# Expert gate and up weights laid eight successive rows to a partition, with strided transposes of the gathered rows to match

### What does this kernel compute?

```python
D_MODEL, D_EXPERT, N_EXPERTS, TOP_K = 1024, 512, 16, 2
...
    t = n.reshape(bsz * s, d)
...
    for e in range(N_EXPERTS):
        hdn = jax.nn.silu(t @ w1[e]) * (t @ w3[e])      # w_exp_gate, w_exp_up: 1024 x 512
        out = out + gate[:, e:e + 1] * (hdn @ w2[e])    # w_exp_down: 512 x 1024
```

### What does the change do?

The 1024 rows of a gate or up weight matrix were laid out with row k·128 + p on partition p in chunk k; now row 8p + k lies there, so that a partition takes eight successive rows, 16 KB of memory in one piece where it took eight rows of 2 KB from eight places. The products sum over the same rows in another grouping, so the turned rows have to be grouped alike: block k of the turn now takes columns k, k + 8, k + 16, ... of the gathered rows instead of 128 successive ones. The operand of the weight load in a turn has therefore a step of 8 float32 elements (32 bytes) from one element to the next. The down weights, the gathers, the products and the order of instructions stay as they were.

```diff
                 w = src[bass.ds(e, 1), :, :].rearrange("a r n -> (a r) n")
                 dst = ring[:, s, :].rearrange("p (k n) -> p k n", k=F4) if src is w_exp_down else slot3(s)
-                sp.dma_start(dst, w.rearrange("(k p) n -> p k n", p=P)).then_inc(ring_in[s], 16)
+                by_partition = w.rearrange("(k p) n -> p k n" if src is w_exp_down else "(p k) n -> p k n", p=P)
+                sp.dma_start(dst, by_partition).then_inc(ring_in[s], 16)
...
+            def every_eighth(rows, k):
+
+                return rows.rearrange("t (p k) -> t k p", k=KD)[:, k, :]
+
             def turned_over(part, par):
 
                 for a in range(4 if part < 2 else KD):
                     if part < 2:
                         k = 4 * part + a
-                        q = nc.tensor.transpose(bank[4][:, a * P:(a + 1) * P], moe["xg", par][:, k * P:(k + 1) * P], ident[:])
+                        q = nc.tensor.transpose(bank[4][:, a * P:(a + 1) * P], every_eighth(moe["xg", par], k), ident[:])
                     else:
-                        q = nc.tensor.transpose(bank[4][:, a * CAP2:(a + 1) * CAP2], moe["xg2", par][:, a * P:(a + 1) * P], ident[0:CAP2, 0:CAP2])
+                        q = nc.tensor.transpose(bank[4][:, a * CAP2:(a + 1) * CAP2], every_eighth(moe["xg2", par], a), ident[0:CAP2, 0:CAP2])
                 q.then_inc(t_full, 1)
```

More of the change, by code:

```diff
@@ L1029, in first_turn @@
                         k = 4 * part + a
-                        q = nc.tensor.transpose(b[:, a * P:(a + 1) * P], moe["xg", 0][:, k * P:(k + 1) * P], ident[:])
+                        q = nc.tensor.transpose(b[:, a * P:(a + 1) * P], every_eighth(moe["xg", 0], k), ident[:])
                     else:
-                        q = nc.tensor.transpose(b[:, a * CAP2:(a + 1) * CAP2], moe["xg2", 0][:, a * P:(a + 1) * P], ident[0:CAP2, 0:CAP2])
+                        q = nc.tensor.transpose(b[:, a * CAP2:(a + 1) * CAP2], every_eighth(moe["xg2", 0], a), ident[0:CAP2, 0:CAP2])
                 q.then_inc(t_full, 1)
```

### What did one profiled run look like?

How to read it: one execution, slowest core, us unless ns; L and a number is a source line. 1 busy time by engine, 2 the same in 40 slices (tenths; PEclk the granted TensorE clock), 3 DMA queues, 4 the chain that set the end, 5 groups by cost and what they waited for, 6 DMA issues and landing times.

```text
span 734.9 us, 12297 instructions
## 1 busy us (share of the span) xinstructions
PE 705.7 (96%) x4512; PEld 608.3 (83%) x4513; DVE 414.3 (56%) x737; ACT 323.5 (44%) x598; POOL 126.3 (17%) x169
## 2 busy tenths in 40 slices
PE   5999999999999979999999999999999999899996
PEld 4987778688788749989998998999999999848885
DVE  5863998795655587434444243344545443577664
ACT  6508767574402335333433233244434433475243
POOL 3475110050001120000000000000010000035320
PEclk9999999999999999999999999999999999999998
DMA  9927974404134287977988578799999999363302
GB/s 314 294 50 247 269 187 158 173 1 154 47 126 173 104 297 276 365 262 297 352 313 311 201 289 277 278 340 340 336 384 337 324 337 357 134 214 115 114 29 87
DMA packets 78804, 170.20 MB, mean 232 GB/s; under 512 B 7709, under 2 KB 19433, under 8 KB 78762
## 3 DMA queue, kind: packets, MB, share of 16 engines
q1 hardware_dynamic: 70768, 143.10, 55.2%
q0 software_dynamic: 4448, 14.62, 6.3%
q10 hardware_dynamic: 3546, 11.91, 4.2%
HBM read 143.99 MB, written 24.05 MB: 229 GB/s over the span
## 4 chain that ended last, share of the span: by engine, by line
PE 91%; DVE 4%; ACT 2%; issue 2%; POOL 0%; DMA 0%; ACTq 0%; POOLq 0%; DVEq 0%
PE bank L780 35%; PE bank L1041 33%; PE bank L1050 4%; PE bank L1052 4%; PE bank L1051 4%; PE bank L760 2%; PE bank L1019 2%; PE bank L828 1%; PE bank L952 1%; PE bank L1062 1%; PE bank L1059 1%; PE bank L768 1%; DVE ring_r L1951 1%; DVE regX_r L1670 1%; ACT regR L1220 1%
## 5 line engine op out<-in xcount | busy, mean ns | idle before, releaser
L780 PE MATMUL bank<-ring_r,regT_r 128*128 128x512 f32 (+1 forms) x648 | 161.5, 384 | 1.6 <-ACT regR L1220 1.6
L780 PEld LDWEIGHTS bank<-ring_r,regT_r 128*128 128x128 f32 x648 | 117.6, 188 | 25.9 <-issue 3.4
L1041 PE MATMUL bank<-regT,ring 128*128 128x128 f32 (+1 forms) x1024 | 123.7, 282 | 2.8 <-issue 1.9
L1041 PEld LDWEIGHTS bank<-regT,ring 128*128 128x128 f32 x1024 | 121.7, 191 | 5.2 <-issue 4.9
L1041 PE MATMUL bank<-regN,ring 128*128 128x128 f32 (+1 forms) x1024 | 123.2, 281 | 0.1
L1041 PEld LDWEIGHTS bank<-regN,ring 128*128 128x128 f32 x1024 | 122.1, 191 | 1.1 <-issue 0.5
L780 PE MATMUL bank<-regT_r,ring_r 128*128 128x256 f32 (+1 forms) x256 | 65.9, 347 | 2.3 <-POOL ring_r L644 2.3
L678 POOL DMA_INDIRECT regT<-n_scratch,idsi x15 | 13.8, 921 | 292.9 <-PEq L1008 203.1
L1885 DVE TENSOR_TENSOR regR<-regR,bank 128x256 f32<-128x256 f32 x32 | 13.5, 422 | 87.0 <-ACT regR L1380 86.6
L1380 ACT ACTIVATE regR<-bank 128x320 f32<-128x320 f32 x32 | 13.8, 431 | 90.4 <-PE bank L1041 90.4
L780 PEld LDWEIGHTS bank<-regT_r,ring_r 128*128 128x128 f32 x256 | 46.1, 199 | 7.7 <-DVE h_r L1554 2.4
(11 more groups left out here) (336 smaller groups left out, 1220.5 us busy)
## 6 DMA issues: line engine op xcount, KB each, us to landing
ring<-in_w_exp_down SPq DMA_DIRECT2D x16, 2048.0 KB, 15.7
ring<-in_w_exp_gate SPq DMA_DIRECT2D x16, 2048.0 KB, 9.1
ring<-in_w_exp_up SPq DMA_DIRECT2D x16, 2048.0 KB, 16.4
ring<-in_w_in SPq DMA_DIRECT2D x3, 2048.0 KB, 12.0
y_scratch<-zeros SPq DMA_DIRECT2D x4, 1408.0 KB, 12.7
y_scratch<-regN ACTq DMA_DIRECT2D x11, 384.0 KB
h<-in_x_sample SPq DMA_DIRECT2D x8, 512.0 KB, 9.8
y_scratch<-zeros SPq DMA_DIRECT2D x4, 1024.0 KB, 10.6
```

Source lines behind the costliest of these rows:

```text
L780: q = nc.tensor.matmul(out, a[i], b[j], start=(k == n == 0), stop=(k == len(terms) - 1 and n == 2))
L1041: q = nc.tensor.matmul(bank[b][:, col:col + n], slot3(s)[:, k, f * P:(f + 1) * P], moe["xT", par][:, k, 0:n], start=(k == 0), stop=(k == K ...
```

### How fast was the old version?

| What | Before |
|---|---|
| Median of 3 runs | 736.85 us |
| The profiled execution's own time | 736.85 us |
| Its span in the trace | 734.9 us |
| TensorE (PE) busy, whole span | 705.7 us (96%) |
| PE busy from 276 to 640 us (the expert rounds) | 361.94 of 364.00 us |
| DMA share, and granted clock, from 276 to 640 us | 0.84, and 1.00 |
| Wait of the SyncE queue at L543 for products of L1041, 14 times | 211.3 us |
| Gate weights, issue to landing, median of 16 loads of 2048 KB | 9.1 us |
| Up weights, the same | 16.4 us |

### What happened to the run time?

The kernel now needs 0.62% more time.

The kernel with the change takes 741.45 us (median of 5 runs, 740.18 to 742.82) against 736.85 us before: a ratio of 1.0062, with a 95% interval from 1.0043 to 1.0081. It is slower by 4.6 us. The profiled execution took 740.18 us (before: 736.85 us), its span is 738.3 us.

A forecast was written before the change was run, and what follows sets the result against it. TensorE was taken to bound the expert rounds, busy 361.94 of 364.00 us. With turns costing little or nothing and transfers gaining nothing on the path, the forecast was 737.2 us, range 735.0 to 743.0; the 3.5 us doubling stayed conditional.

The forecast's parts named there:

- likeliest case: Whole kernel: strided turns cost little or nothing, transfers gain nothing on the path; 737.2 us, chance 0.46 for within 0.2%.
- a quicker weight load gives nothing back: Expert rounds: gate and up transfers landing sooner only wait in the ring; at most part of TensorE's 2.06 us idle returns.
- if the step doubles a load: Turns of the expert rounds: load of 61 ns becomes 122 ns, losing at most 1.5 + 2.0 = 3.5 us.
- the large turns' term: 128 large turns of 110 ns each: a doubled load of 122 ns loses at most 128 x 12 ns = 1.5 us.
- longer transfers change nothing on the path but what they give back: Gate and up loads: longer pieces may shorten transfers and lower the 0.84 DMA share, but likeliest gain nothing on the path.
- The strongest way to the other side: Turns: a strided load taking four times as long, 244 ns, costs 23 us and gives 760 us; no separate chance given.

### Why was the prediction right and wrong?

The prediction was 737.2 us in a range of 735.0 to 743.0 us, with no measurable change as the likeliest case. The measured 741.45 us lies in the range, but the likeliest case was wrong: the kernel is slower by 4.6 us (ratio 1.0062, 1.0043 to 1.0081).

**The main cause.** The change has two costs. The strided loads made the small turns (eight transposes of the 32 further rows, in four of the rounds) slower, 0.99 us for eight in place of 0.61 us; and the opening of the rounds took longer, because the long pieces of the weight loads held up a small store that the first gather needs, and because TensorE's clock fell to half behind the wait. Each part of the change was measured alone: the strided turns made the kernel 1.0039 times as long (3.0 us), the new weight layout 1.0037 times (2.8 us). Their sum, 5.8 us, is more than the 4.6 us of the change, though inside its interval (3.2 to 6.0 us); in the profiles each alone brought a half-clock stretch at the opening, which the change has once.

In the profiles, from the last embedding product (270.25 us before, 269.35 us after) to the end of the chain's down products (639.20 and 642.66 us) the path grew from 368.95 to 373.31 us, by 4.36 us. Of this the small turns in four rounds are 4 x (0.99 - 0.61) = 1.5 us, the first round's turns to the first product 0.2 us net, the longer wait ahead of the first turns 2.25 - 1.41 = 0.8 us, and the half-clock stretch behind them 8.95 - 7.40 = 1.55 us. That makes 4.1 us; 0.3 us is left unassigned. This accounts for one execution. It is the fastest of the change's five, 740.18 us at a mean granted clock of 0.994, and the other four took 741.25 to 742.82 us at 0.988 to 0.993. No trace shows what these lost beyond it; their lower clock suggests further stretches at half clock.

**That a quicker weight load gives nothing back, since its queue waits for TensorE anyway: right.** The gate load landed in 7.9 us where it took 9.1, and the queue only waited longer for its slots, 213.3 against 211.3 us.

**That, if the step doubles a load, the 128 large turns lose at most 1.5 us and the 32 small ones 2.0 us: the mechanism right, the large turns' term too large.** Small loads began 61 ns apart before and 108 ns apart after, 1.8 times as far. The large turns lost nothing: four take 0.44 us in both kernels, and with the step in the large turns alone the ratio was 1.000 (0.9991 to 1.001). The small ones lost 0.38 us for each eight where 0.49 us was priced, 1.5 us in all. The Trainium skill, SBUF — State Buffer, section Specifications (TRN2), says that each access that crosses to a new 16-byte line pays a penalty. The loads of this case, whose step of 32 bytes takes a new line at each element, agree, 187 ns against 141; no run tried another step.

**The likeliest case, that the step costs little or nothing: wrong.** This was the step of the forecast that failed first: the doubling that it priced as an if came nearly true (1.8 times), it cost 1.5 us in the small turns, and the forecast of 737.2 us took it for next to nothing.

**That the longer transfers change nothing on the path but what they give back: wrong.** This was the larger miss: the working had no term for what long pieces do to other transfers, and none for the clock. The opening that it left out cost 0.2 + 0.8 + 1.55 us, some 2.5 us. The gate and up loads of the first experts run beside the last store of normalised tokens. With the long pieces the first gather followed the issue of that store by 11.3 us (9.2 us before). With only the three early loads back in the old layout it was 9.3 us, and with the new layout but contiguous turns 11.7 us. Of the 2 us the gather gives part back: it took 1.25 us where it had taken 2.47 us, beside DMA engines that were idle from 268 to 270 us. TensorE's wait grew by 0.8 us, or by 1.4 us with the layout alone.

The traces show the mechanism. While the store's queue and that of the weights were both at work, 68 packets of the store went out beside 67 of the weights before (263 to 264 us), and 19 beside 20 after (262 to 263 us); with the weights' packets eight times as long, the store moved 0.08 MB in that microsecond in place of 0.28 MB. The Trainium skill, DMA: Bandwidth & Descriptors, section Queues, rings and completion order, has each DMA engine take turns between queues by whole packets. The equal counts agree with that.

**The clock.** Between the last embedding product and the first product of round 0 TensorE does only turns and waits. In two experiments three more products stood ahead of the last embedding product, so that TensorE worked through the wait. In the eight profiles the stretch of turns and waits lasted 2.85 us (both kernels with filled waits), 3.76 us (large turns alone strided) and 3.96 us (before), and the granted clock stayed at 1.00; it lasted 4.25 us (all turns strided), 4.46 us (early loads restored), 4.98 us (the change) and 5.07 us (new layout alone), and the clock fell to about half. Both parts of the change lengthen this stretch, each alone showed the fall, and with the wait filled it was absent in both kernels where that was tried. These are eight single executions, and low stretches stand elsewhere in some of them too: between 10 and 20 us in four, between 640 and 650 us in three. The mean granted clock over all runs, which does not say where a low stretch lies, points the same way with one exception: 0.9938 in 18 runs of before (0.9946 in 11 others), 0.9942 with the large turns alone, 0.9943 with each filled wait, 0.9920 with all turns strided, 0.9908 with the layout alone and 0.9914 with the change; but 0.9937 with the early loads restored, the kernel whose profile has the longest low stretch. Before is not free of low stretches: 7 of those 18 runs were below 0.993 and took a mean of 737.1 us, the 11 at 0.995 or above 736.1 us.

**The range.** That 735.0 to 743.0 us held the measured time is partly luck. The priced doubling comes to 736.85 + 3.5 = 740.3 us, below the measured 741.45 us; its 1.5 us for the large turns did not come, and the opening, which had no term, cost some 2.5 us.

**The strongest way to the other side**, a load four times as long that gives 760 us, did not happen; the load's spacing grew 1.8 times.

What stays open is how much of the 4.6 us each part is to within a microsecond: the intervals of the runs are about 1 us wide on each side, and the half-clock stretch varies from run to run.

### What carries over to other kernels?

A strided weight load is free only as far as the time from one load to the next (108 ns here, though one load takes 187 ns) stays below that from one matmul to the next: price it where the matmul is shortest (here 32 columns, not 128). Before making transfers longer that already have slack, look for a small transfer that shares the DMA engines with them and that the path waits for. And where TensorE comes out of a wait, look at the granted clock of what follows, since here a wait that grew by 0.8 us was followed by a stretch that cost 1.55 us more.

### What did the runs show of the hardware that was not expected?

- A step of 32 bytes between float32 elements made the weight load of 128 columns 187 ns in place of 141 ns from 128 partitions, and 197 in place of 136 ns from 32.
- With weight transfers in pieces of 16 KB, a 512 KB store in flight beside them was followed by what waited for it 11.3 to 11.7 us after its issue, against 9.1 to 9.4 us with pieces of 2 KB (three and five profiles). While both were in flight their queues sent equally many packets, 19 beside 20 and 68 beside 67, so that the store got 0.08 MB of a microsecond in place of 0.28 MB.
- With a wait of only 1.52 us, followed by eight large and eight small strided turns, the clock still fell to half, and the next 64 matmuls took 9.03 us in place of 7.40 us.
